# Every second weight tile, from tile 72 on, issued by ScalarE on its own queue

## Chip, cores and metric

The kernel runs on the 8 cores of one Trainium2 chip. The cores exchange nothing: each computes 64 of the 256 tokens and half of the 2048 output columns, and streams the weights that it needs from memory for itself. The metric is the device time in microseconds of the slowest core.

## The reference

One layer of a bidirectional encoder in float32, with x of shape (1, 256, 2048), 256 memory tokens and a hidden width of 5632:

```
xn   = rms_norm(x, attn_norm)
proj = xn @ w_in                      # 5152 columns, split among the head groups
y    = concat(gla_group(..), natten_group(..), memory_group(..))
x    = x + y @ w_out
h    = rms_norm(x, ffn_norm)
gate, up = split(h @ ffn_w13)
x    = x + (silu(gate) * up) @ ffn_w2
```

The three head groups are gated linear attention, a neighbourhood attention over a 4 x 64 grid, and attention into the memory tokens.

## The kernel before

The weights come as one stream of 174 tiles, `wstream[0]` to `wstream[173]`. A tile is 128 partitions x 4 x 512 float32, 8 KB a partition, 1,048,576 bytes in all. TensorE works through it in order, in 348 units (`U_END`), two for each tile. Units 0 to 95 are the projections, 96 (`U_OUT`) to 127 the output projection, and from 128 (`U_FFN`) on come 11 chunks `f` of the feed-forward part, each with 8 units of gate (from `gate_unit(f)`), 8 of up (from `up_unit(f)`) and 4 of down (from `down_unit(f)`). `gate_unit(f)` is 124 + 20 f for f > 0; in the last chunk the order is gate, up, down of chunk 9 (units 340 to 343), down of chunk 10 (344 to 347).

A unit outside the all-token projections is two weight rows of 512 columns against a stationary of 64 columns (`folded`, L886). A tile makes four such matmuls, eight MATMUL records at L889. All units signal the semaphore `unit_done`.

Where a tile lands is set by `ring()` (L92). Nine buffers `raw` exist from the start; at the tiles in `LATE_SLOTS` nine more join that earlier parts of the kernel no longer need: `keys_gla`, `k_e`, `memory`, three of `w_late`, two of `A_late` and part of `stage`. From tile 71 on 18 slots take turns, and `before[n]`, the tile whose slot tile n takes over, is n - 18. Thus tiles 54 and 72 use `k_e`, tiles 58 and 76 `stage`, and an even tile always follows an even one.

All tiles are issued by SP (the sync engine) in `load(n)`, L324 to L333, called in order by the loop at L368. For tile n it waits until both units of tile `before[n]` are done (`unit_done` at 2 before[n] + 2) and issues one transfer of the whole tile, which raises `raw_landed[slot[n]]` by 16 when it has landed. TensorE waits for that semaphore ahead of each unit (L926). The SP block ends with the two stores of the result.

ScalarE's program (L509 to L677) is a loop over the same 348 steps, in which each piece of work stands at a step `u`. In the feed-forward part it copies gate out of PSUM at step `gate_unit(f) + 11` (L667, waits for unit gate_unit(f) + 8, so u - 3), applies Silu at + 14 (L672) and copies up at `up_unit(f) + 11` (L677, waits for u - 3 as well; both the last chunk's up copy and its fold stand earlier, at + 8). TensorE folds gate and up between units (`fold_T`, L893 and L896, eight small matmuls) at steps gate_unit(f) + 12 and up_unit(f) + 12 (+ 8 in the last chunk). In the last 16 tiles, 158 to 173, four folds stand, at units 316, 328, 336 and 340. VectorE multiplies Silu(gate) by up (L697), which the down units of that chunk wait for, and makes the result at the end (L872, L873). In the output projection ScalarE squares four pieces of x1 at steps 127 to 133 (L655).

Of the kernel before, what the change touches and what calls it, by code (L numbers as in the profile page):

```python
# [31 lines left out]
CH = 512  # L32
# [48 lines left out]
TILES = U_END // 2  # L81
# [5 lines left out]
def splits_before(u):  # L87

    return sum(w < u for w in SPLIT)

def ring():  # L92

    free, uses, before = list(range(RAW_SLOTS)), {}, []
    slot, turn = [], []
    for n in range(TILES):
        if n in LATE_SLOTS:
            free.insert(0, RAW_SLOTS + LATE_SLOTS.index(n))
        s = free.pop(0)
        free.append(s)  # L100
        before.append(uses[s][-1] if s in uses else None)
        uses.setdefault(s, []).append(n)
        slot.append(s)
        turn.append(len(uses[s]))
    return slot, turn, before

def gate_unit(f):

    return U_FFN + (20 * f - 4 if f else 0)  # L110

def up_unit(f):

    return gate_unit(f) + (8 if f in (0, FC - 1) else 12)
# [21 lines left out]
def build_layer(nc, wstream, memT, mem_tok, xT_in, x_in, vec, consts, maskb, gate_w, wg2s, bias_in, out):  # L137
    with ExitStack() as ctx:
# [14 lines left out]
        def sem(name):  # L153
            return ctx.enter_context(nc.semaphore(name))
# [32 lines left out]
        raw = [raw_ring[:, i] for i in range(RAW_SLOTS)] + [  # L187
            keys_gla[:].rearrange("p i (j c) -> p (i j) c", c=CH), k_e[:].rearrange("p h d t -> p h (d t)"),
            memory[:].rearrange("p i (j c) -> p (i j) c", c=CH),
            *(w_late[:, i] for i in range(UNIT_SLOTS)), *(A_late[:, i] for i in range(2)),  # L190
            quarters[:, :, 1, :]]
        slot, turn, before = ring()
        half = sb("half", [P, 16])
        vcol = sb("vcol", [P, V_COLS])
# [66 lines left out]
        raw_landed = [sem(f"raw_landed{i}") for i in range(RAW_SLOTS + len(LATE_SLOTS))]  # L261
        hi_ready, lo_ready, unit_done = sem("hi_ready"), sem("lo_ready"), sem("unit_done")
# [59 lines left out]
        @block.sync  # L322
        def _(sp):
            def load(n):  # L324

                if before[n] is not None:
                    for u in (2 * before[n], 2 * before[n] + 1):
                        sp.wait_ge(lo_ready, splits_before(u) + 1) if u in SPLIT else sp.wait_ge(unit_done, u + 1)
                elif n in LATE_SLOTS:

                    sp.wait_ge(*((g_ke, 2), (g_scored, 2), (a_pv, 2), *[(unit_done, SPLIT[-1] + 1)] * (UNIT_SLOTS + 2), (px, 8)
                                 )[LATE_SLOTS.index(n)])
                sp.dma_start(raw[slot[n]], wstream[n].rearrange("p (k c) -> p k c", c=CH)).then_inc(raw_landed[slot[n]], 16)  # L333

            sp.dma_start(vcol[:], vec).then_inc(vec_landed, 16)

            first = wstream[0].rearrange("p (k c) -> p k c", c=CH)
            x_q = x_in.rearrange("i p (t c) -> i p t c", t=NT)
            sp.dma_start(stage[:, 0:512], memT[0, :, 0:512]).then_inc(memT_first, 16)
            sp.dma_start(raw[0][:, 0:2], first[:, 0:2]).then_inc(raw_first, 16)  # L340
            sp.dma_start(stage[:, 512:1024], memT[0, :, 512:1024]).then_inc(memT_landed[0], 16)
            sp.dma_start(raw[0][:, 2:4], first[:, 2:4]).then_inc(raw_landed[0], 16)
            for i in range(1, 4):
                sp.dma_start(stage[:, 1024 * i:1024 * (i + 1)], memT[i]).then_inc(memT_landed[i], 16)  # L344
                load(i)

            def load_xT(i):
                sp.dma_start(xT[i // 2][:, 4 * (i % 2):4 * (i % 2) + 4].rearrange("p k t -> p (k t)"), xT_in[i]
                             ).then_inc(xT_landed[i], 16)

            load(4)
            load(5)
            for t in range(NT):
                sp.dma_start(m_tok[t], mem_tok[t]).then_inc(mem_tok_landed[t], 16)
            load(6)
            load_xT(0)
            load(7)
            load_xT(1)
            sp.dma_start(const[:], consts).then_inc(const_landed, 16)
            load(8)  # L360
            load_xT(2)
            load(9)
            load_xT(3)
            sp.dma_start(gate_raw, gate_w.rearrange("p (k r) -> p k r", r=RANK)).then_inc(gate_landed, 16)
            sp.wait_ge(mT_lo, 8)
            for i in range(4):
                sp.dma_start(quarters[:, i], x_q[i]).then_inc(x_landed[i], 16)
            for n in range(10, TILES):  # L368
                load(n)
                if n == 15:  # L370
                    sp.wait_ge(xT_lo, 8)
                    sp.dma_start(wg2, wg2s.rearrange("p (d c) -> p d c", d=2)).then_inc(wg2_landed, 16)
                if n == 20:
                    sp.dma_start(bias, bias_in.rearrange("p (j k) -> p j k", k=T)).then_inc(bias_landed, 16)
                    sp.dma_start(mask_b[:], maskb.rearrange("p (t q) -> p t q", t=NT)).then_inc(mask_landed, 16)
            for c in range(2):
                sp.wait_ge(result_ready, c + 1)
                sp.dma_start(out[:, c * CH:(c + 1) * CH], result[:, c, :]).then_inc(out_stored, 16)
            sp.wait_ge(out_stored, 32)
# [74 lines left out]
        def _(act):  # L454
# [54 lines left out]
            for u in range(U_END):  # L509
# [138 lines left out]
                for c in range(4):  # L648
                    if u == 127 + 2 * c:
                        act.wait_ge(x1_dup, c + 1)  # L650
                        if c:
                            act.wait_ge(x1_squared, c)
                        else:
                            act.wait_ge(o_summed, 2)
                        act.activation(sq_own, ps[:, 4 + c % 2, :], ACT.Square, accum_out=ssq_h[:, c:c + 1]  # L655
                                       ).then_inc(x1_squared, 1)
                        if c < 2:

                            act.activation(x1_own[:, c, :], ps[0:TQ, 4 + c, :], ACT.Copy).then_inc(x1_kept, 1)
                for f in range(FC):  # L660
                    if u == gate_unit(f) + 11:
                        act.wait_ge(unit_done, gate_unit(f) + 8)
                        if f == 0:
                            act.wait_ge(rstd_h_ready, 1)
                        else:
                            act.wait_ge(gateT, f)
                        act.activation(gate_f, ps[:, 2, :], ACT.Copy, scale=rstd_h).then_inc(gate_evac, 1)  # L667
                    if u == gate_unit(f) + 14:
                        act.wait_ge(gateT, f + 1)
                        if f:  # L670
                            act.wait_ge(h_ready, f)
                        act.activation(silu_g, ps[:, 4, 0:4 * TQ], ACT.Silu).then_inc(silu_ready, 1)  # L672
                    if u == up_unit(f) + 11 - 3 * (f == FC - 1):
                        act.wait_ge(unit_done, up_unit(f) + 8)
                        if f:
                            act.wait_ge(upT, f)
                        act.activation(up_f, ps[:, 3, :], ACT.Copy, scale=rstd_h).then_inc(up_evac, 1)  # L677
# [571 lines left out]
```

## Time and profile before

| | us |
|---|---|
| median of 3 runs | 597.65 |
| lowest and highest run | 597.39, 613.5 |
| the profiled execution | 604.03 |
| its span, core 6 (the slowest) | 601.8 |
| spans of the other cores | 595.0 to 601.1 |

The span runs from the first to the last instruction of a core. Profiled executions come with a time of their own, here 604.03. Engine shares are of the span. The rows are in a section below.

### The profile page before, as it was taken

What the parts mean: (1) busy time and instruction counts of PE and PEld (TensorE: products, weight loads), DVE (VectorE), ACT (ScalarE), POOL (GpSimd) and SP (SyncE); (2) the same over time, 40 slices, a digit from 0 to 9 for tenths busy, and PEclk for the clock granted to TensorE, in tenths of its full rate; (3) what the DMA queues carried; (4) which work ended last, traced back from release to release, by engine and by line L of the source; (5) the groups of instructions that cost most, each with busy time, mean ns of one, the idle gap of its engine ahead of it and who ended that gap; (6) DMA issues with size and microseconds to landing.
All of it is one profiled execution on the core that took longest, in us unless ns stands there. A gap on an engine that the chain in (4) does not pass through costs nothing.

```text
span 601.8 us, 5825 instructions; the slowest of 8 cores (595.0 to 601.8 us)
## 1 busy us (share of the span) xinstructions
PE 499.1 (83%) x2354; PEld 238.2 (40%) x2354; DVE 111.2 (18%) x182; ACT 132.5 (22%) x219; POOL 35.4 (6%) x45
## 2 busy tenths in 40 slices
PE   8999789999999999999997676767766777677665
PEld 3786466566656574433432121212222222222221
DVE  2736432494432002111000000000000000000002
ACT  4638262852331424002100000000000000000010
POOL 1002200220321010100000000000000000000000
PEclk9999999999999999999999999999999999999999
DMA  7999999999989999999999999999999999999992
GB/s 197 328 332 331 336 323 329 334 325 315 316 273 297 313 340 330 337 340 331 327 337 336 340 339 337 337 328 339 342 334 330 338 334 340 336 333 330 339 338 83
DMA packets 31034, 192.95 MB, mean 321 GB/s; under 512 B 3296, under 2 KB 3424, under 8 KB 9504
## 3 DMA queue, kind: packets, MB, share of 16 engines
q1 hardware_dynamic: 31008, 192.58, 96.7%
q8 instruction: 19, 0.31, 0.2%
q14 instruction: 7, 0.06, 0.0%
HBM read 192.31 MB, written 0.26 MB: 320 GB/s over the span
## 4 chain that ended last, share of the span: by engine, by line
DMA 55%; PE 41%; SPq 2%; DVE 1%; ACT 1%; issue 0%; DVEq 0%
DMA raw<-wstream 27%; PE ps L889 17%; DMA A_late<-wstream 11%; PE ps L882 11%; DMA stage<-wstream 6%; DMA soft<-xT_in 6%; DMA k_e<-wstream 5%; PE ps L944 3%; PE ps L896 3%; PE ps L1087 2%; PE ps L902 1%; SPq L333 1%; PE ps L1022 1%; PE ps L999 1%; SPq L344 1%; PE ps L1037 1%
## 5 line engine op out<-in xcount | busy, mean ns | idle before, releaser
L889 PE MATMUL ps<-raw,x1T_s 128*64 128x512 f32 x352 | 85.8, 604 | 29.7 <-DMA raw<-wstream 29.6
L882 PE MATMUL ps<-w_hi,A_hi 128*128 128x512 f32 x160 | 64.9, 405 | 6.4 <-DVE w_lo L686 6.3
L882 PE MATMUL ps<-w_lo,A_hi 128*128 128x512 f32 x160 | 62.5, 391 | 0.0
L882 PE MATMUL ps<-w_hi,A_lo 128*128 128x512 f32 x160 | 62.4, 390 | 0.0
L697 DVE TENSOR_TENSOR hT_s<-ps,silu_g 128x256 f32<-128x256 f32 x11 | 4.7, 425 | 303.7 <-PE ps L896 303.7
L686 DVE TENSOR_TENSOR w_lo<-raw,w_hi 128x1024 fp32r<-128x1024 f32 x38 | 49.4, 1306 | 52.8 <-ACT w_hi L466 52.6
L889 PEld LDWEIGHTS ps<-raw,x1T_s 128*64 128x64 f32 x352 | 21.4, 136 | 84.6 <-DMA raw<-wstream 59.2
L466 ACT ACTIVATE w_hi<-raw 128x1024 fp32r<-128x1024 f32 x38 | 39.6, 1053 | 42.0 <-DMA raw<-wstream 31.3
L889 PE MATMUL ps<-raw,own_x 128*64 128x512 f32 x152 | 39.1, 627 | 1.8 <-DMA raw<-wstream 1.8
L882 PEld LDWEIGHTS ps<-w_hi,A_hi 128*128 128x128 f32 x160 | 30.0, 188 | 24.4 <-DVE w_lo L686 11.9
L889 PE MATMUL ps<-w_late,x1T_s 128*64 128x512 f32 x120 | 28.6, 603 | 10.8 <-DMA w_late<-wstream 10.8
L882 PEld LDWEIGHTS ps<-w_hi,A_lo 128*128 128x128 f32 x160 | 30.0, 188 | 6.6
L667 ACT ACTIVATE gate_f<-ps,stat 128x512 f32<-128x512 f32 x11 | 7.6, 687 | 113.3 <-PE ps L889 113.3
L889 PE MATMUL ps<-raw,hT_s 128*64 128x512 f32 x88 | 21.5, 605 | 13.1 <-DMA raw<-wstream 13.1
L882 PEld LDWEIGHTS ps<-w_lo,A_hi 128*128 128x128 f32 x160 | 30.1, 188 | 5.6
L677 ACT ACTIVATE up_f<-ps,stat 128x512 f32<-128x512 f32 x11 | 7.6, 687 | 83.3 <-PE ps L889 83.3
L889 PE MATMUL ps<-A_late,x1T_s 128*64 128x512 f32 x80 | 19.8, 606 | 6.8 <-DMA A_late<-wstream 6.8
L672 ACT ACTIVATE silu_g<-ps 128x256 f32<-128x256 f32 x11 | 4.2, 384 | 88.0 <-PE ps L896 88.0
L889 PEld LDWEIGHTS ps<-w_late,x1T_s 128*64 128x64 f32 x120 | 7.4, 136 | 30.2 <-DMA w_late<-wstream 20.9
L889 PEld LDWEIGHTS ps<-raw,hT_s 128*64 128x64 f32 x88 | 5.3, 136 | 28.2 <-DMA raw<-wstream 21.9
L889 PEld LDWEIGHTS ps<-raw,own_x 128*64 128x64 f32 x152 | 9.1, 138 | 17.2 <-issue 15.0
L889 PE MATMUL ps<-stage,x1T_s 128*64 128x512 f32 x40 | 10.1, 610 | 6.7 <-DMA stage<-wstream 6.7
(187 smaller groups left out, 488.3 us busy)
## 6 DMA issues: line engine op xcount, KB each, us to landing
raw<-wstream SPq DMA_DIRECT2D x106, 1024.0 KB, 25.7
w_late<-wstream SPq DMA_DIRECT2D x21, 1024.0 KB, 33.2
A_late<-wstream SPq DMA_DIRECT2D x14, 1024.0 KB, 32.6
keys_gla<-wstream SPq DMA_DIRECT2D x9, 1024.0 KB, 25.6
k_e<-wstream SPq DMA_DIRECT2D x8, 1024.0 KB, 32.8
memory<-wstream SPq DMA_DIRECT2D x8, 1024.0 KB, 25.5
stage<-wstream SPq DMA_DIRECT2D x7, 1024.0 KB, 33.4
stage<-x_in SPq DMA_DIRECT2D x4, 512.0 KB, 21.2
```

The lines of the kernel that those rows point to most:

```text
L333: sp.dma_start(raw[slot[n]], wstream[n].rearrange("p (k c) -> p k c", c=CH)).then_inc(raw_landed[slot[n]], 16)
L344: sp.dma_start(stage[:, 1024 * i:1024 * (i + 1)], memT[i]).then_inc(memT_landed[i], 16)
L466: act.activation(w_hi[:, i % UNIT_SLOTS], raw[slot[n]][:, 2 * (u % 2):2 * (u % 2) + 2], ACT.Copy).then_inc(hi_ready, 1)
L667: act.activation(gate_f, ps[:, 2, :], ACT.Copy, scale=rstd_h).then_inc(gate_evac, 1)
L677: act.activation(up_f, ps[:, 3, :], ACT.Copy, scale=rstd_h).then_inc(up_evac, 1)
L686: dve.tensor_tensor(w_lo[:, i % UNIT_SLOTS], raw[slot[u // 2]][:, 2 * (u % 2):2 * (u % 2) + 2], w_hi[:, i % UNIT_SLOTS].bitcast(F32), ALU. ...
L882: mm = pe.matmul(ps[:, BANK[c] + t, :], tokens(2 * q + k, part, t), w[:, s, k, :], start=q == 0 and k == 0 and n == 0, stop=q == 7 and k = ...
L889: mm = pe.matmul(ps[k * TQ:(k + 1) * TQ, bank, :], stationary(k), raw[slot[u // 2]][:, 2 * (u % 2) + k, :], start=first, stop=last)
L896: mm = pe.matmul(ps[:, bank, at + j * TQ:at + (j + 1) * TQ], src[:, j * P:(j + 1) * P], fold, start=True, stop=True)
L902: return pe.matmul(ps[:, bank, :], fold2, src, start=True, stop=True)
L944: mm = pe.matmul(ps[k * TQ:(k + 1) * TQ, BANK[c], j * GV:(j + 1) * GV], A_px[:, 2 * q + k, 2 * (c - GV0) + j, :], raw[slot[u // 2]][:, 2 * ...
L1087: mm = pe.matmul(ps[:, PX_BANK[i], (k % 2) * T:(k % 2 + 1) * T], quarters[:, k // 4, t, (k % 4) * P:(k % 4 + 1) * P], gla_pT[:, t].rearran ...
```

## The change

ScalarE issues the odd tiles from 73 to 173, 51 in number, and SP skips them. ScalarE's issue of tile n stands at step u = 2 before[n] + 5 of its loop, after the work on x1 and ahead of the copies and Silu of the same step, and waits for the same semaphore value as SP did, 2 before[n] + 2, which is u - 3. Tile 73 is at step 115, tile 173 at step 315. Transfers issued by ScalarE run on a hardware queue of their own. Slots, semaphores, the order of use and all arithmetic stay.

```diff
+def on_act_queue(n):
+
+    return n >= 72 and n % 2 == 1
...
             for n in range(10, TILES):
-                load(n)
+                if not on_act_queue(n):
+                    load(n)
...
+                for n in range(TILES):
+                    if on_act_queue(n) and u == 2 * before[n] + 5:
+                        act.wait_ge(unit_done, 2 * before[n] + 2)
+                        act.dma_start(raw[slot[n]], wstream[n].rearrange("p (k c) -> p k c", c=CH)
+                                      ).then_inc(raw_landed[slot[n]], 16)
                 for f in range(FC):
                     if u == gate_unit(f) + 11:
```

## Rows read from the trace of the kernel before

**Rows 1.** The page: busy time and share, the 40 slices, the queues (packets, MB, share).

```profile
PE 499.1 (83%) x2354; PEld 238.2 (40%) x2354; DVE 111.2 (18%) x182; ACT 132.5 (22%) x219; POOL 35.4 (6%) x45
...
PE   8999789999999999999997676767766777677665
...
DMA  7999999999989999999999999999999999999992
GB/s 197 328 332 331 336 323 329 334 325 315 316 273 297 313 340 330 337 340 331 327 337 336 340 339 337 337 328 339 342 334 330 338 334 340 336 333 330 339 338 83
...
q1 hardware_dynamic: 31008, 192.58, 96.7%
q8 instruction: 19, 0.31, 0.2%
```

**Rows 2.** Stages: length, busy us of each engine (records), PEclk, DMA share, GB/s.

```profile
265.00:300.00 35.00, 35.00 (x172) 14.35 (x170) 4.08 (x9) 7.13 (x15) 0.74 (x2) 1.00 0.99 331
312.00:567.00 255.00, 175.34 (x780) 53.68 (x776) 3.40 (x8) 14.07 (x24) 0.00 (x0) 1.00 1.00 336
567.00:590.00 23.00, 17.44 (x84) 6.46 (x86) 0.85 (x2) 1.76 (x3) 0.00 (x0) 1.00 0.95 328
590.00:595.00 5.00, 2.96 (x14) 0.63 (x10) 0.00 (x0) 0.00 (x0) 0.00 (x0) 1.00 0.08 31
...
570.00:590.00 20.00, 14.55 (x70) 4.97 (x70) 0.42 (x1) 1.76 (x3) 0.00 (x0) 1.00 0.94 324
```

**Rows 3.** TensorE's waits from 265 to 597 us: total, times, longest.

```profile
PE ps L889 <- DMA raw<-wstream: 42.7, 39, 2.0
PE ps L889 <- DMA w_late<-wstream: 14.4, 12, 1.7
```

**Rows 4.** The end of the chain of waits: start, us, what.

```profile
567.25 28.38 DMA raw<-wstream
...
595.67 1.96 PE ps L889 x8
...
597.66 0.70 DVE result L872
...
598.38 0.69 DVE result L873
```

**Rows 5.** The same chain where TensorE sets the pace.

```profile
279.02 8.73 PE ps L889 x40
287.75 1.03 PE ps L896 x8
288.79 7.02 PE ps L889 x32
```

**Rows 6.** Line L333 from 312 to 567: issue ns min/median/max, and landing.

```profile
L333 SPq DMA_DIRECT2D raw<-wstream x40: 505/2709/16162, 312.4 to 560.6; - x40
...
DMA to landing us min/median/max: 23.9/32.9/38.0
```

**Rows 7.** SP's queue in order of time: start, us, issue.

```profile
252.36 0.33 SPq L333 DMA_DIRECT2D k_e<-wstream  x1
254.08 4.23 SPq L333 DMA_DIRECT2D raw<-wstream  x3
```

**Rows 8.** ScalarE in order of time over ten tiles; idle time ahead in brackets.

```profile
402.17 0.69 ACT L677 ACTIVATE up_f<-ps,stat 128x512 f32<-128x512 f32 x1 [9.65 <-PE ps L889]
414.47 0.69 ACT L667 ACTIVATE gate_f<-ps,stat 128x512 f32<-128x512 f32 x1 [11.61 <-PE ps L889]
423.92 0.38 ACT L672 ACTIVATE silu_g<-ps 128x256 f32<-128x256 f32 x1 [8.76 <-PE ps L896]
```

**Rows 9.** Issues from 250 to 262 us: KB each, us to landing.

```profile
k_e<-wstream SPq DMA_DIRECT2D x1, 1024.0 KB, 24.1
```

**Rows 10.** TensorE in order of time, tile 58.

```profile
257.72 1.89 PE L889 MATMUL ps<-stage,yT_s 128*64 128x512 f32 x8
```

**Rows 11.** Waits over the whole span: total, times, longest.

```profile
PEld ps L889 <- issue: 92.4, 314, 0.8
```

## The prediction

> **What bounds the kernel now.** I read the page first, then the stages, the chain of waits, TensorE's waits, and last SP's issues. The page gives TensorE 499.1 us of 601.8 and one DMA queue, q1, 96.7% of sixteen engines [rows 1]. The reader should not stop at either share: the slices say which one binds where. TensorE is full up to slice 23 and falls to 6 or 7 tenths after it, while the DMA row stays at 9 throughout. By stage [rows 2]: from 265 to 300 us TensorE is busy all 35.0 us; from 312 to 567 it is busy 175.34 of 255 at a granted clock of 1.00, its full level, and the DMA share is 1.00 at 336 GB/s. A weight tile is 1,048,576 bytes, so one lands every 3.12 us (my division). From 312 us the stream of tiles is therefore the bound. The waits say the same: from 265 to 597 us TensorE's matmuls wait for nothing but landings, 42.7 us for the plain ring slots alone [rows 3]. The chain's end shows the tail: the last tile lands at 595.63, TensorE works 1.96, VectorE 0.70 and 0.69, then the store [rows 4].
>
> Two further readings matter. When its tiles are there, TensorE needs 8.73 us for 40 matmuls and 7.02 for 32, 1.75 us a tile, and 1.03 for a fold [rows 5]. There are two folds in ten tiles, so a pair of tiles costs 3.50 + 0.41 = 3.9 us against 6.24 for two landings. And SP is not what holds the stream back: in the bound stage its issue takes 2.7 us at the median and up to 16.2 because the queue is full, and a tile lands 32.9 us (median) after its issue [rows 6], 10 to 11 tiles at 3.12. A queue that always has so many tiles waiting cannot be starved by its issuer.
>
> **The change, part by part.** Removed: 51 of SP's issues (73, 75, ... 173) with their waits. Nothing behind SP was waiting for SP, so this gains nothing: 0 us.
>
> Added: 51 issues on ScalarE. An issue into a queue with room takes 0.33 us [rows 7], one into SP's full queue 2.7 at the median [rows 6]; these are the bounds. I take the lower, since ACT's queue will be short (below): 51 x 0.33 = 17 us over 300, under ScalarE's idle time, 11.6 us before gate_f, 8.8 before silu_g, 9.7 before up_f [rows 8]. The cover is good: the issue at step u waits for unit u - 3, which is what the evacuation of gate or up at step u waits for too, so it never holds an evacuation longer than the 0.33 it takes. The last one stands at step 2 x 155 + 5 = 315 of 348, ahead of the tail. Without cover a copy would come 0.33 us late and a fold with it, into a TensorE that has over 2 us to spare in a pair. 0 us.
>
> Moved: the order in which tiles land. This is where I put the cost. Tile 72 (k_e) is issued at 252.36 and lands after 24.1 us [rows 7, 9], 7.7 tiles at 3.12, so SP's queue holds about 8 tiles, 65 to 72, when tile 73 goes out at 254. TensorE is then at tile 56 or 57 (stage, which is tile 58, is used from 257.72 [rows 10]), with some 8 tiles landed ahead of it. ACT's queue is empty, so 73 would no longer wait behind those 8. If the engines share their time equally between two queues that hold work, SP's tiles land every 6.24 us: 72 lands 7.7 x 6.24 = 48 us after 254, at about 302 instead of 276.5. In these 48 us ACT's queue lands 48 / 6.24 = 7.7 odd tiles, for which slots come free in time (87 needs slot 69, whose tile lands three turns before 72). The odd tiles then lead by about 8. The lead stays: every pair that TensorE uses frees one slot for each queue, and each queue lands one tile in 6.24 us. While it stays it costs nothing, as the engines are as full as before and TensorE does two tiles in 3.9 us of each 6.24.
>
> It is paid at the end. The same bytes at the same rate put the last landing at 595.6 again. But the odd tiles are all there about 25 us earlier, and the last 8 landings are the even tiles 158 to 172, alone, 3.12 us apart. Each releases a pair, and a pair costs TensorE 3.9 us: TensorE becomes the bound. From the landing of 158 at 595.6 - 7 x 3.12 = 573.8, sixteen tiles and four folds take 16 x 1.755 + 4 x 1.03 = 32.2 us, to 606.0; it ended at 597.6 before. That is 8.4. Between 567 and 590 the rate is 328 GB/s [rows 2], 3.2 us a tile, which makes it 7.8. I take 8.
>
> The trace of before has one busy queue and so no row of how two share. The bounds: if tiles land in order of issue whatever their queue, the lead is 0 and so is the cost, except that 172 and 173 may land together, up to 1.75 us. If shared, the lead is capped by the nine slots of each queue: 18 tiles and four folds are 35.7 us, less 8 x 3.12 and the 1.96 of before, 8.8. A clock of 0.94, as between 570 and 590 us [rows 2], would add 2 in these 32 us. I take sharing because of q8: it moved 19 packets in the run [rows 1] while q1 held 24 to 33 us of work, and the longest idle time that TensorE's weight loads have from issue is 0.8 us [rows 11]. Had instruction packets queued behind q1's, some engine would show a gap of that size.
>
> On this the Trainium skill, DMA: Bandwidth & Descriptors, Queues, rings and completion order, says that each DMA engine goes round robin between the queues that it has work for, packet by packet. By that rule the sum is the +8; were it false, +0 to 2. The trace's q8 row agrees as far as it goes; no row here has two loaded queues.
>
> Sum: 0 + 0 + 8. Against the profiled execution: 601.8 + 8 = 609.8 of span (its time was 604.0). The median of the runs is 597.65, some 4 us under that span, so **605.5 us**, +1.3%.
>
> **Rivals.** (a) Order kept. For it: ring and issue are in tile order, both queues wait for slots eighteen tiles back. Against it: q8 above. Price 0 to 2: 599.
>
> (b) Faster stream. Two queues let an engine work on one while the other's packet is late. For it: the best slices reach 340 to 342 GB/s against a mean of 336 [rows 1], and between 590 and 595 us the DMA share is 0.08 [rows 2], one straggler finishing the last tile. Against it: the share is 1.00 already. Price: 278 us x (1 - 336/342) = 4.9, with the straggler's 5.6 at best 10.5; 592 with half of it and no lead, 595 with all of it and the lead. Over 2% would need both gains and no lead (587) and a little more.
>
> (c) ScalarE held in its issues, the case on the slow side. If its queue is full like SP's, room opens once per own landing, 6.24 us. A block of ten tiles costs TensorE 10 x 1.755 + 2.06 = 19.6, with both copies (0.69 each) exposed 21; each of the two folds waits for a copy held by up to 6.24: 33.5 against 31.2. Nine blocks x 2.3 = 21: 619. It decides from a hold of 5.1 us on. For it: SP's issues show such holds. Against it: 9 slots per queue is less than the 10 to 11 tiles that one queue holds now, and ACT's queue should hold one or two.
>
> **How the numbers follow.** The lead with its tail 0.55 (605.5, own range 601 to 609), (a) 0.20, (b) 0.12, (c) 0.08, others 0.05. The lead at its cap with the lower clock is 597.65 + 10.8, 608.5; milder holds of ScalarE, 5.5 us instead of 6.24, would give 605. The range goes a little past these, 593 to 612, and leaves out most of (c) and the better half of (b). Two per cent, about what a measurement of this kernel tells from no change, is 585.7 and 609.6. Faster takes 0.05 out of (b); slower takes (c) and the upper edge of the lead with a mild (c), 0.15; same 0.80.
>
> **What would show it.** Time from issue to landing splits: about 50 us or more on SP, about 10 on ACT. From 310 on TensorE waits only before even tiles, over 2 us each, never before odd ones. The DMA share falls to almost nothing some 10 us before the end, and TensorE's last 30 us have no wait. The rate from 312 to 567 stays at 336. ACT's issues take under 1 us each. Wrong would be: equal landing times on both queues (a), a rate above 340 (b), ACT's issues of several us with folds waiting for copies (c).

## The result and the profile after

The changed kernel takes 609.02 us (608.58 to 609.93, 4 runs) against 599.24 for the kernel before beside it: a ratio of 1.0183, 95% interval 1.0153 to 1.0212. Some cores can fall into a slower state, at a lower granted clock: the 599.24 is a median with one such run in it (613.5), while all ratios are of runs outside it, and by that ratio the loss is about 11 us. Measured again in the experiment e11_after, it was 1.0138 (1.008 to 1.0196). The prediction was 605.5 in a range of 593 to 612. The interval reaches past 2%, so whether the loss is over or under 2% is not settled.

The page of the changed kernel, its busy time, slices and queues, answers to [rows 1]:

```profile
PE 521.1 (86%) x2354; PEld 256.5 (42%) x2354; DVE 111.4 (18%) x182; ACT 132.8 (22%) x219; POOL 35.5 (6%) x45
...
PE   8999599999999999999657945993687776869997
...
PEclk9999889999999999999969895996987978868888
DMA  8999999999889999999999999999999999999950
GB/s 252 334 335 339 334 328 329 341 291 327 278 278 307 309 343 348 342 339 311 345 338 348 338 321 338 340 339 344 327 336 341 343 342 339 322 338 343 333 209 17
...
q1 hardware_dynamic: 23664, 139.10, 69.3%
q10 hardware_dynamic: 7344, 53.48, 25.3%
```

Three things have changed. There is a second hardware queue, q10. TensorE's row is no longer even in the second half, and its clock row has lost up to four tenths. And the DMA row ends earlier: 5 and 0 in the last two slices, where it was 9 and 2, while TensorE's last three are full. The stages, to be held against [rows 2]:

```profile
265.00:300.00 35.00, 32.97 (x157) 12.70 (x156) 4.08 (x9) 6.75 (x14) 0.74 (x2) 1.00 0.99 328
...
312.00:567.00 255.00, 195.47 (x804) 69.81 (x802) 3.40 (x8) 14.45 (x25) 0.00 (x0) 0.85 1.00 337
567.00:590.00 23.00, 21.26 (x88) 7.43 (x85) 0.42 (x1) 1.38 (x2) 0.00 (x0) 0.81 0.81 281
590.00:595.00 5.00, 5.00 (x22) 1.85 (x22) 0.00 (x0) 1.07 (x2) 0.00 (x0) 0.81 0.02 3
595.00:607.00 12.00, 8.14 (x33) 2.68 (x32) 3.18 (x5) 0.00 (x0) 0.00 (x0) 0.81 0.10 22
```

From 312 to 567 us the engines carry what they did, 337 GB/s against 336. From 590 on they carry nothing but the result, and TensorE is still at work, at a granted clock of 0.81 of full speed. The chain of waits shows the same end; it answers to [rows 4]:

```profile
529.86 47.85 DMA raw<-wstream
...
577.75 1.28 PE ps L900 x4
...
580.25 8.56 PE ps L900 x32
...
595.62 7.54 PE ps L900 x28
...
603.18 0.69 DVE result L883
```

The last link to a landing is at 577.7 us. Behind it come 25 us of TensorE without a wait; in the kernel before it was 1.96.

The time can be put into two pieces for each core, from the landing semaphores of its trace: from the landing of tile 60, ahead of the switch, to the last landing, and from there to the end of the span. In the mean of the eight cores the first went from 356.3 to 353.2 us, the second, the tail, from 6.1 to 17.2. So the stream of tiles is not slower. The tail is 11.1 us longer, which is the whole of the loss between the runs. The two pieces together are only 8.0 longer; the profile of the kernel before is of an execution of 604.03 us, some 6 above that kernel's median.

How the two queues fare is told by the time from issue to landing, from 312 to 560 us. ScalarE's issues first, their durations in ns and then the time to landing; [rows 6] is the one queue of before:

```profile
L669 ACTq DMA_DIRECT2D raw<-wstream x23: 334/334/335, 318.9 to 557.6; - x23
...
DMA to landing us min/median/max: 10.4/14.6/22.5
```

and SP's:

```profile
L338 SPq DMA_DIRECT2D raw<-wstream x18: 327/4946/15556, 320.0 to 550.7; - x18
...
DMA to landing us min/median/max: 33.2/46.1/59.8
```

ScalarE's odd tiles land in 14.6 us, SP's even ones in 46.1. The odd tiles lie ready, and TensorE waits for the even ones. Its waits from 265 to 600 us, in total, number and longest, against [rows 3]:

```profile
PE ps L900 <- DMA stage<-wstream: 38.7, 5, 11.6
PE ps L900 <- DMA raw<-wstream: 18.7, 12, 3.2
PE ps L900 <- DMA A_late<-wstream: 6.8, 3, 3.5
```

The waits are fewer, some 26 instead of 80. The slot `memory`, which holds odd tiles only, has none left. What I had not foreseen is the first line: 38.7 us in five waits for one slot, `stage`.

### The profile page after: what moved, and what is told of

It is laid out like the page before. It is cut to its first block, busy times and chain, and to the rows that moved or that the text cites. A ratio compares the mean times of both kernels' runs of the same rounds, so it can differ in the third digit from the quotient of the medians.

```text
span 607.3 us, 5774 instructions; the slowest of 8 cores (600.0 to 607.3 us)
## 1 busy us (share of the span) xinstructions
PE 521.1 (86%) x2354; PEld 256.5 (42%) x2354; DVE 111.4 (18%) x182; ACT 132.8 (22%) x219; POOL 35.5 (6%) x45
## 4 chain that ended last, share of the span: by engine, by line
PE 50%; DMA 39%; another core or an unknown queue 6%; SPq 2%; ACT 1%; DVE 1%; issue 0%; DVEq 0%; ACTq 0%
PE ps L900 26%; DMA raw<-wstream 18%; PE ps L893 11%; DMA keys_gla<-wstream 8%; DMA A_late<-wstream 8%; DMA soft<-xT_in 5%; PE ps L907 4%; PE ps L955 3%; PE ps L1098 2%; SPq L338 1%; PE ps L1033 1%; PE ps L913 1%; PE ps L1010 1%; PE ps L1048 1%; PE ps L1069 1%
## 5 line engine op out<-in xcount | busy, mean ns | idle before, releaser
L900 PE MATMUL ps<-raw,x1T_s 128*64 128x512 f32 x352 | 92.0, 653 | 16.4 <-DMA raw<-wstream 16.3
L893 PE MATMUL ps<-w_hi,A_hi 128*128 128x512 f32 x160 | 66.2, 414 | 5.1 <-DVE w_lo L697 5.1
L900 PEld LDWEIGHTS ps<-raw,x1T_s 128*64 128x64 f32 x352 | 25.2, 148 | 71.2 <-issue 43.6
L472 ACT ACTIVATE w_hi<-raw 128x1024 fp32r<-128x1024 f32 x38 | 39.9, 1054 | 38.7 <-DMA raw<-wstream 24.9
L900 PE MATMUL ps<-stage,x1T_s 128*64 128x512 f32 x40 | 15.6, 900 | 28.9 <-DMA stage<-wstream 28.9
L900 PE MATMUL ps<-raw,own_x 128*64 128x512 f32 x152 | 37.6, 607 | 1.3 <-DMA raw<-wstream 1.3
L900 PE MATMUL ps<-A_late,x1T_s 128*64 128x512 f32 x80 | 24.7, 759 | 6.8 <-DMA A_late<-wstream 6.8
L900 PE MATMUL ps<-raw,hT_s 128*64 128x512 f32 x88 | 22.6, 640 | 2.4 <-DMA raw<-wstream 2.4
L907 PEld LDWEIGHTS ps<-const,up_f 128*128 128x128 f32 x88 | 14.4, 249 | 12.4 <-issue 11.4
L900 PEld LDWEIGHTS ps<-stage,x1T_s 128*64 128x64 f32 x40 | 3.1, 185 | 35.9 <-DMA stage<-wstream 32.4
L900 PEld LDWEIGHTS ps<-w_late,x1T_s 128*64 128x64 f32 x120 | 8.7, 144 | 21.3 <-issue 16.4
## 6 DMA issues: line engine op xcount, KB each, us to landing
raw<-wstream ACTq DMA_DIRECT2D x30, 1024.0 KB, 14.6
```

Of the source, the lines that this page charges most:

```text
L472: act.activation(w_hi[:, i % UNIT_SLOTS], raw[slot[n]][:, 2 * (u % 2):2 * (u % 2) + 2], ACT.Copy).then_inc(hi_ready, 1)
L893: mm = pe.matmul(ps[:, BANK[c] + t, :], tokens(2 * q + k, part, t), w[:, s, k, :], start=q == 0 and k == 0 and n == 0, stop=q == 7 and k = ...
L900: mm = pe.matmul(ps[k * TQ:(k + 1) * TQ, bank, :], stationary(k), raw[slot[u // 2]][:, 2 * (u % 2) + k, :], start=first, stop=last)
L907: mm = pe.matmul(ps[:, bank, at + j * TQ:at + (j + 1) * TQ], src[:, j * P:(j + 1) * P], fold, start=True, stop=True)
```

## Experiments

The theory L was: the odd tiles overtake SP's backlog at the switch, keep that lead, and the lead is paid at the end, where the last even tiles land alone and each releases two tiles of work. The rivals were Q, that a second queue or issues on ScalarE cost by themselves, and C, that the lower clock is the loss. Theory P came with the slot `stage`: its tiles go to memory with a stride (`quarters[:, :, 1, :]`), in rows of 2 KB where all others have 8, so four packets instead of one; if engines take turns between the queues packet by packet, such a tile gets a fifth of the bytes. Tails below are means over the cores unless a core is named; in the kernel before it is 6.1.

**Take the lead away, keep both queues: e2_gate3.**

```diff
-                    if on_act_queue(n) and u == 2 * before[n] + 5:
+                    if on_act_queue(n) and u == 2 * (n - 3):
                         act.wait_ge(unit_done, 2 * before[n] + 2)
+                        act.wait_ge(raw_landed[slot[n - 3]], 16 * turn[n - 3])
```

> The changed kernel with ScalarE's issue of tile n moved to step 2(n - 3) and made to wait until tile n - 3 (an even one, SP's) has landed. Both queues and all 51 issues stay, only the lead of the odd tiles is bounded to about one tile. Theory L (the loss is the lead, paid in a tail in which TensorE is the bound): odd and even tiles land in turn, the last landing is at about 595 us of the span, TensorE works 2 to 4 us after it, the time is 598 to 602. Rival Q (a second queue, or issues on ScalarE, cost by themselves): 606 to 609 as in the changed kernel. The clock, if idle stretches of 10 us are what lowers it, is back at 0.98 or more.

1.0004 (0.9981 to 1.0026). All 51 issues on ScalarE and both queues remain, and the loss is gone. Q falls. The odd tiles led by one at most. The tail is 9.4 us, not 6: on the slowest core the clock stayed at 0.89 from 312 to 567 us and 0.77 from 567 to 590, so that part of the expectation missed. That is 3.3 us more of tail, of which the spans of the cores show 1.2 us in the mean and the ratio nothing; where the rest went was not measured.

**Let the lead arise, use it up before the end: e3_back150.**

```diff
-    return n >= 72 and n % 2 == 1
+    return 72 <= n < 150 and n % 2 == 1
```

> ScalarE issues the odd tiles 73 to 149 only, from 150 on SP issues all. The lead arises as in the changed kernel but is used up before the end: SP's even tiles up to 148 land alone, TensorE falls some 7 us behind, and then single tiles come every 3.12 us, which TensorE needs 1.75 (at a clock of 0.8, 2.2) for, so that it has caught up after 6 to 8 tiles. Theory L: 598 to 602, with no wait-free stretch in the last 30 us. Rival C (the loss is the lower clock of 0.85 from 312 us on, whatever the lead at the end): the clock falls here too, and the time is 605 to 609.

0.9958 (0.9934 to 0.9982): faster than the kernel before, by less than 2%. The tail is 6.5 us. The middle looks like that of the changed kernel, with `stage` waits of 30.9 us in four and a clock of 0.90, and costs nothing. So C falls for the middle. Nor is a low clock at the end a loss by itself: on cores 0 and 1 it was 0.80 to 0.81 from 500 us to the end, and their tails are 6.5 and 6.8 us. The last 43 us of the slowest core:

```profile
560.00:603.00 43.00, 27.77 (x120) 8.85 (x120) 3.60 (x6) 1.76 (x3) 0.00 (x0) 0.96 0.71 234
```

**Switch late: e4_from144.**

```diff
-    return n >= 72 and n % 2 == 1
+    return n >= 144 and n % 2 == 1
```

> ScalarE issues the odd tiles 145 to 173 only, 15 instead of 51. Theory L: the lead comes from SP's backlog of 8 to 10 tiles at the moment of the switch and is complete within some 55 us, before the end, so nearly the whole tail is paid: 605 to 609. Rival Q (a cost for each tile issued on the second queue): 15/51 of 9.8, 2.9 us: 602.

Two of its runs can be compared, 614.4 and 615.4, beside 605.2 at the median for the kernel before. They give no interval; the ratio is about 1.016. The 605 to 609 written for L was counted from 597.65, so it stands for 1.012 to 1.019, and 602 for 1.007. The tail is 15.1 us with 15 issues on ScalarE, 17.2 with 51. The loss does not go with the number of tiles on the second queue, as Q would have it; it is nearly whole after 30 tiles, as L has it.

**Come back too late: e10_back168.**

```diff
-    return n >= 72 and n % 2 == 1
+    return 72 <= n < 168 and n % 2 == 1
```

> ScalarE issues the odd tiles 73 to 167, SP the last six by itself. Theory L: TensorE falls as far behind as in the changed kernel, 11 us, while the even tiles up to 168 land in pairs with what is there, and has only the five single landings 169 to 173 to catch up, 3.12 us each against 1.75 to 2.2: 5 to 7 us. Tail 10 to 12 us, ratio 1.005 to 1.010, between the way back at 150 (0.996) and none (1.018). Rival (it needs only the last pair in order): 0.996 to 1.000.

The tail is 10.0 us in the mean, as expected, but the ratio, 1.0142 (1.0078 to 1.0207), is above the 1.005 to 1.010, since the slowest core sets the time and the cores fall in two groups. On cores 0 to 5 the tail is 6.7 to 8.6 us, on cores 6 and 7 16.7 and 18.5. All of them run one program, with the same lead. The stage from 560 to 590 us of core 0 and of core 6:

```profile
560.00:590.00 30.00, 30.00 (x152) 11.99 (x150) 0.85 (x2) 2.83 (x5) 0.00 (x0) 1.00 0.88 295
...
560.00:590.00 30.00, 30.00 (x126) 11.30 (x124) 0.42 (x1) 2.15 (x4) 0.00 (x0) 0.81 0.87 295
```

TensorE is busy all 30.00 us on both, and does 152 matmuls at a clock of 1.00 and 126 at 0.81. The last 28 matmuls of core 0 and, behind it, of core 7, from their chains:

```profile
587.10 6.18 PE ps L900 x28
...
601.38 7.54 PE ps L900 x28
```

This is the clock's own price, told apart from all else: some 10 us on a stretch in which TensorE is the bound. It doesn't make the loss without the lead, as cores 0 and 1 of e3_back150 show, but it makes a lead dearer.

**Without the 2 KB rows: e5_seventeen.**

```diff
-LATE_SLOTS = (34, 37, 45, 49, 50, 51, 52, 53, 58)
+LATE_SLOTS = (34, 37, 45, 49, 50, 51, 52, 53)
```

> The changed kernel without the slot named stage: 17 slots, every tile lands in rows of 8 KB. Theory P (turns by packet): no tile takes 15 us to land after the one ahead of it in its queue, at most 6 to 7; TensorE's longest wait for a landing is 4 us or less instead of 11.6; the lead from the switch stays at 4 to 7 odd tiles until the end, so the tail after the last landing (17.2 us in the mean of the cores, 6.1 in the kernel before) is still 13 or more. Time 1.010 to 1.016 of the kernel before. If the idle stretch at the stage tiles is what lowers the clock, the granted clock from 312 to 567 us is above 0.93 and the time is at the low end. Rival (the stage tiles are the whole loss, the lead from the switch none): tail 6 to 8 us, ratio 1.00.

1.0111 (1.0069 to 1.0153), tail 12.3 us, longest wait for a landing 3.1. The lead is 3 to 4 odd tiles from the switch to the end, on all cores; in the changed kernel it was 4 to 5 when tile 74 landed, 7 at tiles 130 and 150, and 5 at 158. So the switch makes the first 4, the `stage` tiles add up to 3, and the switch alone makes about 6 of the 11 us of tail. The clock missed again: 0.82 from 312 to 567, though no wait is longer than 3.1 us. One thing more changes with 17 slots: tile n takes over the slot of n - 17, which belonged to the other queue. No run tells what that does to the lead by itself.

**The even tiles to ScalarE: e1_even.**

```diff
-    return n >= 72 and n % 2 == 1
+    return n >= 72 and n % 2 == 0
```

> The even tiles from 72 to 172 go to ScalarE's queue, the odd ones stay with SP; nothing else changes. In the changed kernel the tiles of the slot named stage (76, 94, 112, 130, 148, 166) land in rows of 2 KB, four packets where the others have one, and they are in SP's queue, the one that lags. Theory P (the engines take turns packet by packet): in SP's queue such a tile gets 2 KB for every 8 KB of the other queue, so it needs 5 x 3.12 = 15.6 us, the wait of 11 us before it and the fall of the clock after it; here it stands in the leading queue, whose lead of about 8 tiles shrinks by 1.5 tiles at each of the six. TensorE's longest wait for a landing falls from 11.6 to under 5 us, the granted clock of 312 to 567 us is above 0.93 against 0.85, the lead at the end is 0 to 2 tiles, and the time is 599 to 603. Rival (the turns go by bytes, the stage tile is slow for its write alone): the lead of 8 stays until the end and the tail costs as before, 605 to 609.

1.0159 (1.0107 to 1.0211), where P as I had worked it out gave 599 to 603 and no loss. P's mechanism is there and its arithmetic was wrong. The queues from 334 to 349 us, in which tile 94 of `stage` lands on ScalarE's queue 15.0 us after tile 92:

```profile
q1 hardware_dynamic: 531, 3.88, 73.3%
q10 hardware_dynamic: 535, 1.20, 26.3%
```

531 packets against 535, but 3.88 MB against 1.20. While such a tile takes its 15 us, the other queue lands four, at four fifths of the rate, not two and a half: the shift is three tiles each time. The lead of the even tiles was used up at tile 94, and by tile 130 the odd tiles led by 6 to 7, so the same tail (17.8 us) was paid with the roles changed. ScalarE's queue was now the full one, its issues took up to 16.1 us, and TensorE waited up to 5.3 us for the copies behind them. How much of the loss that is, is not told apart from the lead.

The same two lines of the changed kernel, core 2, from 296 to 311 us, where TensorE waits for tile 76:

```profile
q10 hardware_dynamic: 513, 3.76, 67.8%
q1 hardware_dynamic: 517, 1.52, 32.2%
```

and of e5_seventeen from 262 to 300 us, where all rows are 8 KB:

```profile
q1 hardware_dynamic: 864, 6.29, 50.0%
q10 hardware_dynamic: 864, 6.29, 49.2%
```

**Smaller packets on purpose: e12_halves**, on top of the edit of e5_seventeen.

```diff
-                        act.dma_start(raw[slot[n]], wstream[n].rearrange("p (k c) -> p k c", c=CH)
-                                      ).then_inc(raw_landed[slot[n]], 16)
+                        for k in (0, 2):
+                            act.dma_start(raw[slot[n]][:, k:k + 2], wstream[n].rearrange("p (k c) -> p k c", c=CH)[:, k:k + 2]
+                                          ).then_inc(raw_landed[slot[n]], 16)
```

(The waits for `raw_landed` count 32 for such a tile.)

> Seventeen slots, both queues to the end, and each of ScalarE's tiles goes as two transfers of two rows, so that it lands in packets of 4 KB against 8 KB in SP's queue. Theory P (turns by packet): while both hold work, ScalarE's queue gets a third of the bytes, a tile in 9.4 us against 4.7 in SP's. The lead turns round: SP's even tiles come to lead, the time from issue to landing between 312 and 567 us, 50.6 us at the median for SP and 27.2 for ScalarE with equal packets, becomes under 30 for SP and over 40 for ScalarE, whose queue fills up, so that its issues take several us. The loss stays about the same, 1.005 to 1.015, paid before odd tiles instead of even ones. Rival (turns by bytes or by time): landing times as before, 50 and 27.

The queues from 262 to 300 us:

```profile
q1 hardware_dynamic: 1024, 7.47, 62.3%
q10 hardware_dynamic: 1024, 3.74, 35.0%
```

Equal packets and half the bytes, to the packet. The times to landing turned round as well, 13.2 us at the median for SP and 30.0 for ScalarE's (which count half tiles). Turns go by packet: shown. The ratio, 1.0375 (1.0327 to 1.0422), missed: I had put it at 1.005 to 1.015. TensorE's largest waits from 312 to 600 us are not for landings:

```profile
PE ps L912 <- ACT up_f L693: 89.2, 8, 20.7
```

ScalarE's queue was the full one, its issues held it (twice as many now), and TensorE waited up to 20.7 us for the copy of up. This is what the prediction's rival (c) describes. But a wait of TensorE is no loss by itself while the engines are full, and they were. From 312 to 567 us, this kernel and then e5_seventeen:

```profile
312.00:567.00 255.00, 163.90 (x714) 64.96 (x716) 2.97 (x7) 13.37 (x23) 0.00 (x0) 0.80 1.00 327
...
312.00:567.00 255.00, 205.92 (x784) 69.43 (x780) 3.40 (x8) 14.76 (x25) 0.00 (x0) 0.82 1.00 340
```

The DMA share is 1.00 in both, but it carries 327 GB/s against 340. In this stretch two packets of 4 KB took the engines 2 x 213 = 426 ns in the mean, one of 8 KB 369. The stream from tile 60 to the last landing was 366.5 us, where the other kernels with a second queue have 349.6 to 354.6, and the tail 17.4 against 12.3. So some 12 us or more of the 22.6 that this kernel lost lie in a stream whose engines were busy throughout, with smaller packets. What the holds of ScalarE cost beside that, this run doesn't tell.

**Hold TensorE busy: e8_filler and e9_filler_half**, both on top of the edit of e5_seventeen. The first has one extra matmul in each tile from unit 136 to 315, whose result nobody reads; the second has it 256 wide (`ps[:, 7, 0:T]`, `const[:, 0:T]`).

```diff
+                if 136 <= u < 316 and u % 2 == 1:
+                    pe.matmul(ps[:, 7, :], ident, const[:, 0:CH], start=True, stop=True)
```

> Seventeen slots, both queues to the end, and one more matmul of 128 x 512 in every tile from unit 136 to 315, whose result nobody reads; it ends before the last 16 tiles. TensorE is busier where it waits now, and has the same work in the tail. Theory K (the clock falls because TensorE idles between landings, and the low clock lengthens the tail): the clock of the last 40 us is 0.95 or more, the tail after the last landing 12 to 14 us, the ratio 0.003 to 0.006 lower than without the filler. Rival (the clock falls with load or heat, or has no part in the tail): clock and tail as without it or worse, ratio the same or higher.

1.0144 (1.0109 to 1.0178), tail 17.9 us, clock 0.993 to 0.997 on all cores. The clock did what K said, but the extra matmul took 1.07 us a tile. TensorE was busy without a break (255.00 of 255 us from 312) and never caught up with the landings, so that it came to the tail with more undone than in e5_seventeen, and the tail proves nothing.

> Seventeen slots, both queues to the end, and one extra matmul of 128 x 256 in each tile from unit 136 to 315, half of the extra one that made TensorE itself the bound. A pair of tiles then costs TensorE 3.9 + 1.1 = 5.0 us of the 6.24 in which it lands, so it can keep up, and the tail of 16 tiles has none. Theory K (idling lowers the clock, and the low clock lengthens the tail): clock from 312 to 567 us 0.93 or more against 0.82, clock in the tail 0.97 or more, tail 9 to 11 us against 12.3, ratio 1.006 to 1.010 against 1.0111. Rival (the clock has no part in the loss): tail 12 us or more. If the clock stays at 0.82, activity of this size does not hold it and the question stays open.

1.014 (1.0035 to 1.0245), and again two groups. The clock from 312 to 560 us is 0.99 on core 1 and on core 3. From 560 to 600 us:

```profile
560.00:600.00 40.00, 28.42 (x130) 9.93 (x126) 3.60 (x6) 2.45 (x4) 0.00 (x0) 0.94 0.62 213
...
560.00:600.00 40.00, 33.29 (x132) 12.15 (x130) 0.85 (x2) 2.45 (x4) 0.00 (x0) 0.82 0.58 201
```

Core 1, at 0.94, has a tail of 11.6 us, core 3, at 0.82, one of 20.2; the six cores of the first kind have 11.6 to 13.4. At a high clock a lead of 4 thus costs 5.5 to 7.3 us, at the low one 12 to 14. A busier middle did not keep the clock up in the tail on every core, and where the clock was high K's 9 to 11 us missed as well: the tails are those of e5_seventeen, 11.3 to 13.3, where the middle had 0.82 on the slowest core. A low clock in the middle adds nothing to the tail.

**Both cures: e6_seventeen_back**, the edits of e5_seventeen and e3_back150.

> Seventeen slots, and ScalarE issues the odd tiles 73 to 149 only. It joins the two cures: no stage tile, no lead at the end. Tail 6 to 7 us, ratio 0.994 to 0.998, like the kernel with the way back alone (0.996), since a clock lowered in the middle costs nothing there. If the stage tiles cost something besides the tail, it is under 0.994.

0.9976 (0.9955 to 0.9997), tail 6.2 us. Nothing shows of a gain over e3_back150 by the missing 2 KB rows; the middle is free either way.

**The kernel before, once more: e7_before.**

> The kernel before, once more and on the chip of the next three runs, for its spans. Time the same as before (ratio 1.00). From the landing of tile 60 to the last landing the mean over the cores was 356.3 us in the first profile and 353.2 to 354.6 in the five kernels with a second queue. If the second queue shortens the stream, this is 356 again; if it was that one execution, 353 to 355.

1.001 (0.9996 to 1.0025). Its stream, tile 60 to the last landing, is 351.4 us in the mean of the cores, where e5_seventeen, e6_seventeen_back and e8_filler on the same chip have 349.6, 350.2 and 349.6. My alternatives (356 or 353 to 355) were both off. The first profile was of an execution some 6 us above its kernel's median, this one of an execution 1 us above, so its 356.3 is no measure of the kernel before. The 1.2 to 1.8 us by which the stream is shorter with a second queue, 0.3 to 0.5%, are about what e6_seventeen_back gained. They rest on one profile of each kernel, and those kernels have 17 slots besides. A gain by the second queue is suggested, not shown.

**The changed kernel once more: e11_after.**

> The changed kernel again, on the chip of the next two runs. 1.016 to 1.021 of the kernel before; tail after the last landing 16 to 18 us in the mean of the cores, granted clock 0.80 to 0.90 from 312 us to the end. If the loss depended on the chip, another ratio.

1.0138 (1.008 to 1.0196), tail 17.2 us, clock 0.84 from 312 to 567 us. The measured ratio is under the stated one, which its interval still reaches; the tail is the same to a tenth.

## Why it came out so, step by step

**The bound.** Right. The stream ran at 337 GB/s whoever issued it. Taking 51 issues from SP gained nothing that was measured. (TensorE's row of slices [rows 1] is full up to slice 21, about 316 us, not up to 23; nothing hangs on it.)

**ScalarE's issues cost nothing, 0.33 us each.** Right: 334 ns at the median and 335 at most in the changed kernel, and e2_gate3 is level with the kernel before. It holds on one condition, that ScalarE's queue is the short one. In e1_even and e12_halves it was the long one, and TensorE waited up to 5.3 and 20.7 us for copies.

**The lead of 8 tiles.** Mis-sized: 4 to 5. Tile 72 landed after 38.9 us instead of 24.1 [rows 9]:

```profile
raw<-wstream ACTq DMA_DIRECT2D x3, 1024.0 KB, 13.5
...
k_e<-wstream SPq DMA_DIRECT2D x1, 1024.0 KB, 38.9
```

It is 14.8 us late, which is 4.7 tiles at 3.12 us: that is how many overtook it. I had taken the whole of 24.1 us for backlog, 7.7 tiles. Part of it is the time that a tile needs even at the head of its queue; ScalarE's fastest took 10.4 us where its share of the engines explains 6.24. The `stage` tiles then raised the lead to 7 or 8 each time, and it fell back in between; when tile 164 landed, it was 5.

**The tail.** The mechanism was right: last landings of even tiles alone, TensorE bound, nothing on the engines for the last 15 us. The sum was 8 us at full clock for a lead of 8. With a lead of 5 the same sum has ten tiles and three folds behind the landing of tile 164, 10 x 1.755 + 3 x 1.03 = 20.6 us, less 4 x 3.12 and the 1.96 of before: 6.2. Measured at a high clock it is 6.9 (core 7 of the changed kernel, tail 13.0 in all, clock 0.96 from 560 to 600 us). What made 11 us of it is the term that had only a side remark and 2 us in the range: the clock. On six cores it was 0.81 from 549 us on, a tile cost 2.15 us instead of 1.77 (8 of 28 matmuls in 7.54 and in 6.18 us, above), the ten tiles and three folds took 25.4 us on core 2 (577.75 to 603.16), and the tail was 18 us. The 0.94 behind the side remark was a misreading besides: in that row [rows 2] it is the DMA share, and the clock stands at 1.00. No row of before shows a low clock in the tail.

**The clock.** Of its two levels, 1.2 and 2.4 GHz, the lower is seen in the middle, during and after the long wait for tile 76:

```profile
300.00:304.00 4.00, 0.20 (x2) 0.00 (x0) 0.00 (x0) 0.69 (x1) 0.00 (x0) 1.00 1.01 362
304.00:313.00 9.00, 3.02 (x8) 0.99 (x10) 0.00 (x0) 0.00 (x0) 0.00 (x0) 0.53 1.00 345
```

TensorE had matmuls to run again from 309.98 on, at half speed. The 0.81 of the tail is neither level. The Trainium skill, TensorE: Matmul & The Clock Gate, Seeing it yourself (its note on a peak-current limiter), names 13/16, which is 0.81, for a whole die once three of its cores run dense matmuls. The value agrees. That it takes a whole die does not: in e10_back168 cores 4 and 5 stand at 1.00 while 6 and 7 stand at 0.81. In every profile here in which 0.81 appears, it comes to two neighbouring cores (0 and 1, 2 and 3, 4 and 5, 6 and 7) within 1 us of each other: in the changed kernel to 4 and 5 at 489 us, 0 and 1 at 515, 2 and 3 at 549, and not to 6 and 7. And e8_filler, TensorE busy without a break, kept 0.99. What brings the 0.81 is left open, and so is whether the change does: the two profiles of the kernel before have none, nine of the twelve with a second queue have it, e4_from144, e8_filler and e12_halves don't. Whether it falls on a tail is luck as far as these runs tell. What it is worth there is shown by cores side by side in one execution, with the same program and lead: 10 us in e10_back168, 7 in e9_filler_half, 5 between core 7 and the cores 0 to 5 in the changed kernel itself.

**The sum.** 605.5 was predicted, 609.0 measured, +1.3% and +1.8%: right in direction and in what is paid, the lead in the tail. That the number came so near is luck in part. The lead was 5 and not 8, which takes about 2 us off, and the low clock, for which the sum had nothing, adds about 5.

## To carry to other kernels

Where one stream that is bound by transfers is split over two queues in the middle of a run, the newer queue can overtake the older one's backlog and keep the lead: look at what the consumer has to do when the last transfers land, and go back to one queue early enough (here 24 transfers before the end gave 0.996 instead of 1.018, and six were too few). Two loaded queues moved equal numbers of packets here, so work out each queue's part from the length of its rows. Keep an engine that has other work on the short queue: with the full one ScalarE was held up to 16.1 us in an issue.

## What the runs showed of the hardware that was not expected

- Two loaded queues moved 864 and 864, 1024 and 1024, 513 and 517 packets in the same stretches, with rows of 8 and 8, 8 and 4, and (for the most part) 8 and 2 KB; the bytes went as the rows.
- A full queue held the issuing engine for up to 16.1 us an issue (ScalarE in e1_even), and TensorE waited up to 20.7 us for a copy behind such issues (e12_halves).
- Rows of 4 KB beside rows of 8 KB: 327 GB/s at a DMA share of 1.00, where rows of 8 KB alone carried 340 (e12_halves, e5_seventeen).
- Cores of one execution, with one program and equal work, had clocks of 1.00 and 0.81 over the same 30 us near the end, and tails of 7 and 17 us (e10_back168). The 0.81 came to neighbouring cores in pairs.
- Without a lead a clock of 0.81 to the very end cost nothing: tails of 6.5 and 6.8 us (cores 0 and 1 of e3_back150).
- With a second queue the stream was 0.3 to 0.5% shorter, 1.2 to 1.8 of 351 us, by one profile each; suggested, not shown.
